# Three gate/up tiles of the second expert fetched into a staging area before the block table is awaited

## The diff under test

On SyncE, the loads of expert 1's tiles 0 to 2 go to `staged` and are issued before the wait for the block table, right behind expert 0's tiles 0 and 1. Behind the wait, expert 1's remaining tiles (3 to 7) and its down tiles are loaded directly, as before. GpSimd's copying loop begins with expert 1 in place of expert 2, so three copies more are made, and the number waited for on `stage_in` is one load higher. Besides, GpSimd no longer waits for `lg_ready` ahead of `table_ready`; the block table is computed from those logits. GpSimd's splitting and clearing stay where they are, in front of the loop.

```diff
@@ sync @@
             sp.wait_ge(x1_ready, 3)
             load_gate_up(0, 1)
+            for k in range(STAGED):
+                sp.dma_start(staged[:, k, :], gu_k[1, :, k, :]).then_inc(stage_in[k], 16)
             sp.wait_ge(table_ready, 1)
...
-            load_expert(1, 0)
+            load_expert(1, STAGED)
             with sp.Fori(2, E) as e:
@@ gpsimd @@
             pool.wait_ge(x1_ready, 3)
             iota(block_iota, [[1, ENTRIES]]).then_inc(consts_made, 1)
-            pool.wait_ge(lg_ready, 2)
             pool.wait_ge(table_ready, 1)
...
-            with pool.Fori(2, E) as e:
+            with pool.Fori(1, E) as e:
                 last = pool.value_load(last_block[0:1, bass.ds(e - 1, 1)], min_val=0, max_val=MAX_BLOCKS - 1)
                 for k in range(STAGED):
-                    pool.wait_ge(stage_in[k], e * 16 + (STAGE_IN - 16))
+                    pool.wait_ge(stage_in[k], e * 16 + STAGE_IN)
                     pool.wait_ge(gu_used, last * KC + (k + 1))
                     pool.tensor_copy(gate_up_w[:, k, :], staged[:, k, :]).then_inc(gu_in[k], 16)
```

## The program it belongs to

```
logits = xt @ w_router + b_router
top_v, top_e = top_k(logits, 4);  gate_w = softmax(top_v)
for every expert e, and the tokens that chose it:
    g, u = split(xb @ w_gate_up[e] + b_gate_up[e])     # 1024 x 2048, f32
    hid  = (clip(u, -7, 7) + 1) * min(g, 7) * sigmoid(1.702 * min(g, 7))
    out  = hid @ w_down[e] + b_down[e]                 # 1024 x 1024, f32
y  = sum over the 4 of gate_w * out
hp = layernorm(alpha * x1 + y)
```

## Baseline

| | |
|---|---|
| median of 3 runs | 1320.54 us (1316.88 to 1322.45) |
| span of the profiled execution | 1324.0 us |
| its mean granted TensorE clock | 0.871 |
| TensorE matmul busy | 1024.6 us (77%) |
| VectorE busy | 565.0 us (43%) |
| GpSimd busy | 323.9 us (24%) |
| moved by DMA | 499.13 MB, mean 377 GB/s |
| copy `gate_up_w<-pages_a` on GpSimd (line 1516) | 90 times, 1913 ns each |
| chain that ended last | DMA 40%, TensorE 40%, VectorE 7%, GpSimd 4% |

### Its profile

How to read it: one execution, slowest core, us unless ns; L and a number is a source line. 1 busy time by engine, 2 the same in 40 slices (tenths; PEclk the granted TensorE clock), 3 DMA queues, 4 the chain that set the end, 5 groups by cost and what they waited for, 6 DMA issues and landing times.

```text
span 1324.0 us, 20412 instructions
## 1 busy us (share of the span) xinstructions
PE 1024.6 (77%) x7278; PEld 403.8 (30%) x7279; DVE 565.0 (43%) x953; ACT 228.2 (17%) x503; POOL 323.9 (24%) x227
## 2 busy tenths in 40 slices
PE   7998678987895899955456659965879985868957
PEld 5776343433231233211112113221212331222313
DVE  1699775448541445521112123522514461234315
ACT  1212461222210111200000111110111110101102
POOL 2576721204511100111221111111111112221110
PEclk9999578986997999977777779987978997979978
DMA  9986988997999948699999999899999989999993
GB/s 363 399 316 252 362 339 302 378 370 312 412 415 422 422 189 359 267 422 421 423 422 422 421 422 422 334 408 422 422 421 420 413 331 422 422 421 423 422 422 122
DMA packets 72404, 499.13 MB, mean 377 GB/s; under 512 B 7357, under 2 KB 7930, under 8 KB 19034
## 3 DMA queue, kind: packets, MB, share of 16 engines
q1 hardware_dynamic: 66336, 429.88, 79.1%
q0 software_dynamic: 4688, 67.26, 12.6%
q10 hardware_dynamic: 1354, 1.65, 0.3%
HBM read 496.06 MB, written 2.71 MB: 377 GB/s over the span
## 4 chain that ended last, share of the span: by engine, by line
DMA 40%; PE 40%; DVE 7%; issue 4%; POOL 4%; SPq 3%; ACT 1%; POOLq 0%; ACTq 0%; DVEq 0%
DMA pages_a<-in_w_gate_up 29%; PE bank L942 13%; PE bank L991 11%; DMA down_w<-in_w_down 6%; POOL gate_up_w L1516 3%; PE bank L598 2%; DMA gate_up_w<-in_w_gate_up 2%; PE bank L726 2%; DVE down_w L1574 2%; PE bank L815 2%; SPq L529 1%; PE bank L1003 1%; PE bank L968 1%; DMA pages_b<-in_cache_v,page_row 1%; DMA pages_a<-in_cache_k,page_row 1%
## 5 line engine op out<-in xcount | busy, mean ns | idle before, releaser
L942 PE MATMUL bank<-gate_up_w,pages_b 128*32 128x512 f32 x3264 | 442.8, 650 | 221.2 <-POOL gate_up_w L1516 214.0
L1516 POOL COPY gate_up_w<-pages_a 128x2048 f32<-128x2048 f32 x90 | 171.7, 1913 | 763.0 <-DMA pages_a<-in_w_gate_up 632.3
L1918 DVE TENSOR_TENSOR pages_b<-bank,work 32x512 f32<-32x512 f32 x100 | 68.4, 684 | 468.1 <-ACT work L1288 466.4
L942 PEld LDWEIGHTS bank<-gate_up_w,pages_b 128*32 128x32 f32 x3264 | 89.6, 113 | 461.7 <-POOL gate_up_w L1516 290.3
L991 PE MATMUL bank<-down_w,pages_b 128*32 128x512 f32 x1632 | 188.5, 596 | 10.5 <-DMA down_w<-in_w_down 10.3
L1288 ACT ACTIVATE work<-bank 32x512 f32<-32x512 f32 x100 | 58.9, 589 | 223.3 <-PE bank L991 222.1
L991 PEld LDWEIGHTS bank<-down_w,pages_b 128*32 128x32 f32 x1632 | 51.3, 111 | 141.1 <-issue 113.2
L1282 ACT ACTIVATE pages_b<-bank 128x256 f32<-128x256 f32 x51 | 19.6, 384 | 381.3 <-PE bank L968 381.3
L1943 DVE TENSOR_SCALAR pages_b<-bank 128x256 f32<-128x256 f32 x51 | 21.7, 425 | 142.4 <-PE bank L942 142.4
L598 PE MATMUL bank<-x_cols,gate_up_w 128*128 128x264 f32 x256 | 61.6, 402 | 0.6 <-ACT x_cols L1126 0.6
L598 PEld LDWEIGHTS bank<-x_cols,gate_up_w 128*128 128x128 f32 x256 | 50.3, 199 | 13.3 <-ACT down_w L1126 2.3
(11 more groups left out here) (368 smaller groups left out, 1067.6 us busy)
## 6 DMA issues: line engine op xcount, KB each, us to landing
gate_up_w<-in_w_gate_up SPq DMA_DIRECT2D x166, 1024.0 KB, 15.8
down_w<-in_w_down SPq DMA_DIRECT2D x128, 1024.0 KB, 10.8
pages_a<-in_w_gate_up SPq DMA_DIRECT2D x90, 1024.0 KB, 16.7
gate_up_w<-in_w_in SPq DMA_DIRECT2D x4, 2048.0 KB, 18.6
gate_up_w<-in_w_out SPq DMA_DIRECT2D x1, 4096.0 KB, 17.7
pages_a<-in_w_in SPq DMA_DIRECT2D x1, 2048.0 KB, 25.7
pages_a<-in_w_mem_kv SPq DMA_DIRECT2D x1, 2048.0 KB, 27.8
down_w<-in_cache_mem_v SPq DMA_DIRECT2D x1, 2048.0 KB, 15.1
```

The source lines that it names most:

```text
L942: last = pe.matmul(p_gu[side][g * SLOTS:(g + 1) * SLOTS, :], xg_t[:, k % 4, k // 4, side * SLOTS:(side + 1) * SLOTS], gate_up_w[:, k, :].r ...
L1516: pool.tensor_copy(gate_up_w[:, k, :], staged[:, k, :]).then_inc(gu_in[k], 16)
L1918: dve.tensor_tensor(quad_rows[block * SLOTS:(block + 1) * SLOTS, h * HALF:(h + 1) * HALF], bank[1][h * PAIR:h * PAIR + SLOTS, :], down_par ...
```

## A guess before measuring

The prediction took the weight stream to bound the kernel where the change acts: 1320.5 + 17 us of stream delay = 1337.5 us, with about 1 us regained at the gather perhaps lost to a lower clock; range 1331 to 1343 us.

## Timing with the edit

The edit cost 1.2% of the run time.

The kernel after took 1338.22 us, median of 4 runs (1335.42 to 1339.77), against 1320.66 us for the kernel before, median of 4 (1316.88 to 1322.45). The ratio is 1.0122, with a 95% interval of 1.0099 to 1.0145: slower by 17.6 us. The forecast was 1337.5 us, with a range of 1331 to 1343 us.

A forecast was written before the change was run, and what follows sets the result against it.

The forecast's parts named there:

- The early fetch fills this hole: Between expert 0's last tile and expert 1's first, 3 MB fill the DMA rest of some 8 us, about 7.4 us.
- These tiles reach TensorE through GpSimd, which is busy until 345.17 us: Before block 1, expert 1's first tiles await GpSimd's splitting and clearing; first copy ends near 347.6 us.
- The third tile: In block 1, copies at 1.89 + 0.57 us each end the third near 352.5 us; tile 2 comes about 17 us later.
- The engines rest until about 356 us, the stream is 17 us behind: After expert 1's tiles 3 to 7 land, about 334 us, DMA rests until about 356 us; stream 17 us behind.
- the link named: Block 0's down product, behind block 1's tile 3, moves from 337.38 to about 354.5 us; down tiles' issue to about 355.7.
- Nothing behind makes this up: After expert 1, the stream runs at 403 to 426 GB/s and TensorE-bound stretches start equally late: delay stays.
- About 1 us comes back at the gather: At the gather of the next rows, no more wait for GpSimd: about 1 us back; a lower clock may retake it.
- The strongest way to another end: At later experts, TensorE-bound ones absorb the delay because the stream ran ahead; only the filled hole counts: about 1316 us.

## Afterwards

### Why the prediction was right

The prediction said that the fetch fills a rest of 8 us of the DMA engines but that its tiles now wait behind GpSimd's prologue (its splitting and clearing ahead of the copying loop), so that the weight stream ends up 17 us behind: 1337.5 us. It took 1338.22 us against 1320.66 us. The main cause is shown by three measurements. In the profile TensorE stood 15.66 us ahead of block 1, waiting for GpSimd's copy of a tile that had long landed. With the same three copies made by ScalarE, which was free, the kernel took 1321.05 us: the whole loss is gone. And 7.6 us more of clearing in GpSimd's prologue made the changed kernel 8.2 us slower (1346.41 us) and the kernel before not at all (1321.23 us).

Point by point:

- "The early fetch fills this hole" of the DMA engines: right in the main, and shown to be harmless. With the three early transfers merely added to the kernel before, and not used, it took 1320.19 us, and the DMA engines' rest at 312 to 320 us was all but gone. In the changed kernel the rest shrank from 8.4 to 3.0 us, so that it was filled by 5.4 us and not by the forecast's 7.4.
- "These tiles reach TensorE through GpSimd, which is busy until 345.17 us": right. The exact meeting is luck: GpSimd was done 0.8 us sooner, at 344.34 us, but needed 1.38 us to begin its first copy where 0.5 us had been put, and block 1 began at 347.66 us (first copy's end by the forecast 347.6). With the fetch moved back behind the wait for the block table, 17.4 us later, and the copies kept, the time stayed at 1337.65 us. So the whole price is in the path, none in the time of the fetch.
- The third tile was forecast for 352.5 us, from copies with a gap of 0.57 us between them. Three landed tiles were copied in a row in 5.55 us, to 351.27 us, so the gaps of the kernel before belonged to its waits. TensorE took the tiles at the pace of the copies and at a low clock, 5.38 us for what had taken 2.75 us. The two errors cancel: down product at 354.29 us (forecast 354.5), down tiles at 355.40 us (forecast 355.7).
- "The engines rest until about 356 us, the stream is 17 us behind": right in size. But the link named, the down product behind tile 3 that holds back the down tiles, was only part of it. With that product done ahead of block 1, expert 1's down tiles were issued 21.5 us sooner and the kernel still took 1333.41 us, 12 us over before. The other link is that the places for the next expert's tiles 3 to 7 are freed by TensorE in block 2, and TensorE started block 1 late in any case.
- "Nothing behind makes this up": right. The last expert's down tiles were issued at 1300.01 us against 1283.45 us in the profiled executions, 16.6 us later, the same distance as expert 2's staged tiles (358.63 against 342.06 us). The stream's rate given as the reason, 403 to 426 GB/s, was misread: from 320 us on the slices of before go from 360 to 428. Nothing hung on it.
- "About 1 us comes back at the gather": the wait of 1.17 us for GpSimd's splitting was indeed gone. But it was the sign of something larger that the prediction passed over: the gather is a second deadline of the splitting, and the kernel before has no slack there. When the copies were put in front of the splitting, the gather waited 9.22 us, and the kernel took 1330.52 us where 1325 had been expected.
- The strongest way to another end, that later experts absorb the delay and only the filled hole counts (1316 us; the 7.4 us alone would have made it 1313), did not happen; and even with the copies out of the way the hole was worth nothing. With ScalarE's copies and expert 2's staged tiles issued ahead of expert 1's down tiles, the kernel took 1321.40 us: the rest had moved from 312 us to 352 us, where TensorE frees the places. Cutting TensorE's work between block 0 and block 1 (the spreading of the prompt rows' slots left out) did not help either, 1322.57 us: TensorE then waited 3.54 us for the splitting in place of 1.13 us, and ran at a lower clock before and behind that wait.

So no version here that does all the work beats the kernel before. (With the spreading left out of the kernel before it took 1319.84 us, ratio 0.9973, 0.9948 to 0.9998.) What the runs point to is GpSimd's splitting, which starts when the block table is ready, at about 315 us, and lasts to 342 us. To start it earlier might let the early fetch pay. That is not shown: it would first need proof that the rooms it writes are free by then, and it was not tried.

### What to carry to other kernels

A prefetch helps only if everything between its landing and its use is free as well: before a tile is sent through a copy, find out what stands ahead of that copy in the engine's program, and until when. The slack of an engine's program can be measured by adding work at one point of it, and the same addition in both kernels shows whether a change has used the slack up. It measures only the deadlines behind that point: the splitting had another, ahead of it. A rest of the DMA engines is worth its length only if the next thing the stream waits for is not tied to another engine; here a rest of 8.4 us was cut to 3.8 us (with ScalarE's copies and the staged tiles issued first), and a rest of 3.5 us came back some 35 us later.

### What the runs showed of the hardware

TensorE's granted clock (the share of its full 2.4 GHz) after a wait took part in several results. In the kernel after it was 0.59 in 347 to 354 us, behind a rest of 15.66 us; in 338 to 348 us, within that rest, it was 0.50. A group of 8 gate/up matmuls takes 1.00 us in the chain that ended last, and 1.94 us behind a wait of 21.94 us for a transfer (in the kernel that issues the staged tiles first for every expert). These are the two levels, 2.4 and 1.2 GHz. The Trainium skill ("TensorE: Matmul & The Clock Gate", Part 1) says that the clock is gated by recent activity and has only these two levels; the two durations, nearly 1 to 2, agree with it. What I had not expected is the side effect. With the spreading of the prompt rows left out ahead of a wait for another engine, the work behind the wait was slower: the mean clock in 338 to 348 us was 0.83 against 1.00 with ScalarE's copies, and 0.79 against 1.00 in the kernel before. Each figure is from one profiled execution.

The order of issue in a full DMA queue mattered far more than I had thought: the same weights with the next expert's 3 MB put ahead of each expert's down tiles took 1384.10 us, and a down tile in the chain took 20.66 us to land. The Trainium skill ("DMA: Bandwidth & Descriptors", Queues, rings and completion order) says that each DMA engine consumes one queue's descriptors in ring order; a tile behind others in SyncE's queue then waits for them. This trace agrees: from 900 to 1020 us the median down tile landed 17.6 us behind its issue, against 10.4 us in the kernel before.

Three copies of 128x2048 f32 took 5.52 us on ScalarE and 5.55 us on GpSimd.
